# Retention encoder layer on 8 cores: sample tokens spread over blocks 2 and 3, another order in the retention steps, output projection woven into the up projection, first loads split

### What does this kernel compute?

```
proj = x @ w_in                       # q k v g | conv B, C, x | two merge gates;  (L, 11264)
q, k = rotary(q), rotary(k) / 16      # 4 heads, key dim 256, value dim 512
# retention in chunks of 64, state S carried from chunk to chunk
s = (q_c k_c^T) * decay^|i-j|;  o = s v_c + (q_c S) * decay^(i+1)
S = S * decay^64 + (k_c * decay^(63-j))^T v_c
r = (silu(g) * o / rms(o)) @ w_ret_out                       # (L, 2048) @ (2048, 1024)
u = C * x_h;  conv = w0 u[t-2] + w1 u[t-1] + w2 u[t];  c = (B * conv) @ w_conv_out
m = sigmoid(gate_ret) * r + sigmoid(gate_conv) * c
h = LayerNorm(alpha * x + m @ w_o)                           # (1024, 1024)
a, b = split(h @ w_up)                                       # (1024, 2 * 2816)
y = LayerNorm(alpha * h + (silu(a) * b) @ w_down)
# prompt: 8 x 2048 tokens from a zero state; sample: 32 x 64 tokens from a given state and conv cache
# outputs: y, the new states and the new conv caches of both
```

### What does the change do?

The sample tokens no longer all stand in block 1: block 1 has 6 prompt tiles, blocks 2 and 3 begin with one sample tile each, and all chunks have 384 tokens. The sample states then take two buffers of two streams, used by heads in turn. The modelled clock is gone: each deferred piece now has a fixed place. In a retention step k_tr comes directly after the gate, og_tr of the tile before comes after o_mm, and VectorE's work of the filler units (rotary, convolution) is held back until the state update and the gated norm are emitted. LayerNorm's second half (L), the cast (C) and the transposes (T) of a tile are placed among the units of output and up projection. At the start the first weight block and the first chunk of xT come in four pieces each in turn, the cosines in halves, and no sample states are loaded there. The arithmetic is the same.

```diff
-CHUNKS = [[(0, 256), (256, 512)], [(0, 384), (384, 384)], [(0, 384), (384, 384)]]
+CHUNKS = [[(0, 384), (384, 384)]] * NST
+SPLIT = (("p", 0, 768), ("s", 0, 128), ("p", 768, 640), ("s", 128, 128), ("p", 1408, 640))
...
-        Ss = V3(XR, 0, 8, 512, F32)
+        Ss = [V3(XR, 8192 - 8192 * i, 4, 512, F32) for i in range(2)]
...
+        held = []
+        holding = [False]
+
+        def vec_work(fn):
+            if holding[0]:
+                held.append(fn)
+            else:
+                fn()
+
+        def hold():
+            holding[0] = True
+
+        def release():
+            holding[0] = False
+            while held:
+                held.pop(0)()
...
-                g = s * TS + t * 128
-                if g < NS:
-                    row.append(dict(kind=1, x=xsm[g:g + 128, :], y=ys[g:g + 128, :], seqs=(g // 64, g // 64 + 1)))
+                if s > 0 and t == 0:
+                    r = 128 * (s - 1)
+                    row.append(dict(kind=1, x=xsm[r:r + 128, :], y=ys[r:r + 128, :], seqs=(r // 64, r // 64 + 1)))
                 else:
-                    r = g - NS
+                    r = s * TS + (t - s) * 128
                     row.append(dict(kind=0, x=xp[r:r + 128, :], y=yp[r:r + 128, :]))
...
-                                rope(s, h, which, c0, n, hold[0], hold[1])
+                                vec_work(lambda: rope(s, h, which, c0, n, hold[0], hold[1]))
...
-            later(2200, gated)
-            tick(5 if tl["kind"] else 3, 512)
+            return gated
...
-                    later(900, lambda: nxt(0))
-                    later(901, lambda: nxt(1))
+                    nxt(0)
+                    nxt(1)
...
-                            conv_part(s, c, ci, c0, n, j, hold)
+                            if j == "X":
+                                conv_part(s, c, ci, c0, n, j, hold)
+                            else:
+                                vec_work(lambda: conv_part(s, c, ci, c0, n, j, hold))
...
-                        later(1200, lambda: ln_apply(t))
-                        later(3000, lambda: h_cast(t))
...
+        def head_piece(key, i):
+            wi = BLK[key]
+            sl = wslot[0, key]
+            S.dma("pool", f"hw{i}", [(WR.ap(sl * 4096 + 1024 * i, 512, BF16), w_d[wi, :, 512 * i:512 * i + 512])],
+                  writes=[WR.cells(sl * 4096 + 1024 * i, 1024)])
+
+        def x_piece(i):
+            n = CHUNKS[0][0][1]
+            S.dma("pool", f"hx{i}", [(XT.ap(4 * n * i, 2 * n, BF16), xT_d[:, 2 * n * i:2 * n * i + 2 * n])], writes=[xc[0].c((2 * i, 2 * i + 2))])
+        key0 = W_ORDER[0][1]
+        sl0 = wfree.pop(0)
+        wnext[0] = 1
+        wslot[0, key0] = sl0
+        wleft[0, key0] = USES[key0]
+        for i in range(4):
+            head_piece(key0, i)
+            x_piece(i)
...
+            if s > 0:
+                load_Ss(s, 1)
...
-                fill = units_QK(s, h + 1) + units_V(s, h + 1) if h + 1 < H else conv
+                if h + 1 < H:
+                    qk, v = units_QK(s, h + 1), units_V(s, h + 1)
+                    fill = [qk[0:2] + v[0:1], qk[2:4], v[1:3], qk[4:6] + v[3:4], qk[6:8], v[4:6]]
+                else:
+                    fill = [conv[3 * t:3 * t + 3] for t in range(NT)]
                 for t in range(NT):
                     n1 = (h, t + 1) if t + 1 < NT else (h + 1, 0) if h + 1 < H else None
-                    nf = FILL[t] if h + 1 < H else 2
+                    hold()
                     if n1:
                         gate(s, *n1)
+                        k_tr(s, *n1)
+                    fill[t].pop(0)()
+                    gated = o_mm(s, h, t)
                     if prev:
                         og_tr(s, *prev)
-                    if n1 and n1[1] > 0:
-                        k_tr(s, *n1)
-                    fill.pop(0)()
-                    o_mm(s, h, t)
                     if n1 and (tiles[s][n1[1]]["kind"] == 1 or n1[1] == fpt[s]):
                         cast_state(s, *n1)
-                    fill.pop(0)()
-                    if n1 and n1[1] > 0:
+                    fill[t].pop(0)()
+                    if n1:
                         scores(s, *n1)
                     update(s, h, t)
-                    for _ in range(nf - 2):
-                        fill.pop(0)()
-                    if n1 and n1[1] == 0:
-                        k_tr(s, *n1)
-                        scores(s, *n1)
+                    gated()
+                    release()
+                    run(fill[t])
                     prev = (h, t)
...
-            t1 = CHUNKS[s][1][0] // 128
             mg = units_merge(s, 6, 1) + units_merge(s, 7, 1)
             O = [units_out(s, t) for t in range(NT)]
-            early = [u for t in range(t1) for u in O[t]]
-            run(mg[0:2])
-            done = 0
-            for i, u in enumerate(mg[2:]):
-                u()
-                while done < len(early) and done < (i + 1) * len(early) / 6:
-                    early[done]()
-                    done += 1
+            ups = {(j, ci): units_up(s, j, ci) for j in range(NJ) for ci in range(2)}
+            e0 = [u for j in range(NEARLY) for u in ups[j, 0]]
+
+            def L(t):
+                return lambda: ln_apply(t)
+
+            def C(t):
+                return lambda: h_cast(t)
+
+            def T(t):
+                return lambda: h_tr(t)
+            (gr6, gc6, r6, co6, gr7, gc7, r7, co7) = mg
+            run([gr6, gc6, O[0][0], r6, O[0][1], co6, L(0), O[1][0], gr7, C(0), O[1][1], gc7, L(1), O[2][0], T(0), r7, C(1), O[2][1], co7, L(2),
+                 O[3][0], T(1), O[3][1], C(2)])
             if s + 1 < NST:
                 load_xT(s + 1)
-            ups = {(j, ci): units_up(s, j, ci) for j in range(NJ) for ci in range(2)}
-            for t in range(t1, NT):
-                run(O[t])
-                if t - t1 < t1 - 1:
-                    h_tr(t - t1)
-            for t in range(min(t1 - 1, NT - t1), t1):
-                h_tr(t)
-            NEARLY = 6
-            e0 = [u for j in range(NEARLY) for u in ups[j, 0]]
-            trs = list(range(t1, NT))
-            for i, u in enumerate(e0):
-                u()
-                if trs and i >= 4 and i % 2 == 1:
-                    h_tr(trs.pop(0))
-            while trs:
-                h_tr(trs.pop(0))
+                load_Ss(s + 1, 0)
+            run([O[4][0], L(3), T(2), O[4][1], e0[0], C(3), e0[1], L(4), e0[2], e0[3], C(4), O[5][0], T(3), e0[4], O[5][1], e0[5], L(5), e0[6], T(4), e0[7], C(5)])
+            run(e0[8:-2])
+            T(5)()
+            run(e0[-2:])
```

More of the change, by code:

```diff
@@ L480, in xtile, with load_xT, load_cs, load_Ss @@
             return xTc[s][ci](kc, t * 128 - c0, t * 128 - c0 + 128)
-        def load_xT(s):
-            for ci, (c0, n) in enumerate(CHUNKS[s]):
+        def load_xT(s, which=(0, 1)):
+            for ci in which:
+                c0, n = CHUNKS[s][ci]
                 o = 8 * (s * TS + c0)
                 S.dma("pool", f"xT{ci}", [(XT.ap(16 * c0, 8 * n, BF16), xT_d[:, o:o + 8 * n])], writes=[XT.cells(16 * c0, 16 * n)])
[L487 to L493, removed]
+        def load_cs(s, ci, after=()):
+            c0, n = CHUNKS[s][ci]
+            S.dma("sp", f"cs{ci}", [(cst((0, 2), c0, c0 + n), cs_d[:, :, s * TS + c0:s * TS + c0 + n])], reads=[list(after)],
+                  writes=[cst.c((0, 2), c0, c0 + n)])
+        def load_Ss(s, h):
+            for vi in range(2):
+                q = 2 * (s - 1) + vi
+                sv = Ss[h % 2]
+                S.dma("sp", f"Ss{h % 2}{vi}", [(sv((2 * vi, 2 * vi + 2)), sret[q, h].rearrange("(two p) e -> p two e", p=128))],
+                      writes=[sv.c((2 * vi, 2 * vi + 2))])
         def load_x(s, t):
@@ L694, in update @@
                     q = tl["seqs"][vi]
[L695 to L698, removed]
+                    sv = Ss[h % 2]
+                    S.dma("sp", f"So{h % 2}{vi}", [(ss_o[q, h].rearrange("(two p) e -> p two e", p=128), sv((2 * vi, 2 * vi + 2)))],
+                          reads=[sv.c((2 * vi, 2 * vi + 2))])
+                if h + 2 < H:
+                    load_Ss(s, h + 2)
             else:
@@ L735, in conv_part @@
             ur = ubc[c % 2]
[L736 to L739, removed]
-            else:
[L741 to L749, removed]
+            nsm = 0 if s == 0 else 2
+            off = nsm * 66
+            sv = u[:, 0:132].rearrange("p (s l) -> p s l", s=2)
+            segs = []
+            if ci == 0 and nsm:
+                segs.append((lambda sh: sv[:, :, sh:sh + 64], lambda a: a[:, 0:128].rearrange("p (s l) -> p s l", s=2)))
+                segs.append((lambda sh: u[:, off + sh:off + sh + n - 128], lambda a: a[:, 128:n]))
+            else:
+                d = off + c0 - 64 * nsm
+                segs.append((lambda sh: u[:, d + sh:d + sh + n], lambda a: a))
             b = hold[j]
             if j == "X":
[L752 to L758, removed]
+                if ci == 0:
```

(42 more changed lines are left out.)

77 lines of the change are left out of this document (23 added, 54 removed).

### What does the profiler show before the change?

One profiled execution on the slowest core, in us unless ns is written; L12 is line 12 of the kernel. 1 busy time (PEld: TensorE's weight loads), 2 busy tenths in 40 slices (PEclk: granted clock), 3 DMA queues, 4 the chain that ended last, 5 costly groups with the idle time before them and its releaser, 6 DMA issues.

```text
span 1738.9 us, 27155 instructions; the slowest of 8 cores (1726.7 to 1738.9 us)
## 1 busy us (share of the span) xinstructions
PE 1607.1 (92%) x9178; PEld 882.5 (51%) x9288; DVE 786.0 (45%) x1394; ACT 462.2 (27%) x911; POOL 280.8 (16%) x505
## 2 busy tenths in 40 slices
PE   4989999997999999998999799999998899979997
PEld 2444446554555444444665366544444466546653
DVE  2556465236122665535523722266554552372226
ACT  0445521112211035453111221003555211132100
POOL 2111110113000221111010300022111101031102
PEclk9999999998999999999999899999999999989999
DMA  9987666748764576354555865457543666475531
GB/s 177 196 209 165 149 112 126 121 81 144 128 98 73 109 140 103 66 147 72 100 95 88 160 131 98 73 115 144 106 86 61 121 135 110 74 142 112 99 60 73
DMA packets 59702, 199.84 MB, mean 115 GB/s; under 512 B 6704, under 2 KB 6832, under 8 KB 59440
## 3 DMA queue, kind: packets, MB, share of 16 engines
q0 software_dynamic: 41040, 151.01, 52.4%
q1 hardware_dynamic: 18528, 47.09, 8.0%
HBM read 329.11 MB, written 19.96 MB: 201 GB/s over the span
## 4 chain that ended last, share of the span: by engine, by line
PE 81%; DVE 7%; DMA 5%; issue 4%; POOL 2%; ACT 1%; DVEq 0%; SPq 0%; POOLq 0%; another core or an unknown queue 0%; ACTq 0%
PE P L917 20%; PE P L550 11%; PE P L724 11%; PE P L803 10%; PE P L946 8%; PE P L826 7%; PE P L514 7%; DMA ss_o<-sb_xres 2%; DMA sb_W<-wb 2%; DVE sb_St L687 2%; PE P L876 2%; PE P L624 2%; PE P L678 1%; PE P L655 1%; DVE sb_og L645 1%
## 5 line engine op out<-in xcount | busy, mean ns | idle before, releaser
L917 PE MATMUL P<-sb_R,sb_W 128*128 128x384 bf16 (+2 forms) x2102 | 350.9, 330 | 30.6 <-ACT sb_R L903 30.1
L917 PEld LDWEIGHTS P<-sb_R,sb_W 128*128 128x128 bf16 x2112 | 208.1, 99 | 169.8 <-issue 35.2
L187 POOL DMA_DIRECT2D sb_W<-wb x279 | 153.7, 556 | 817.2 <-PE P L917 310.4
L550 PE MATMUL P<-sb_W,sb_xT 128*128 128x512 bf16 x1117 | 272.1, 386 | 2.2 <-issue 0.7
L724 PE MATMUL P<-sb_xT,sb_W 128*128 128x384 bf16 (+2 forms) x1144 | 201.4, 334 | 0.4
L550 PEld LDWEIGHTS P<-sb_W,sb_xT 128*128 128x128 bf16 x1152 | 112.5, 99 | 129.1 <-issue 8.5
L514 PE MATMUL P<-sb_xT,sb_W 128*128 128x384 bf16 (+2 forms) x765 | 145.5, 338 | 24.1 <-DMA sb_xT<-xT 16.2
L724 PEld LDWEIGHTS P<-sb_xT,sb_W 128*128 128x128 bf16 x1152 | 114.1, 100 | 79.4 <-issue 8.9
L819 DVE TENSOR_TENSOR sb_scr<-P,sb_scr 128x384 f32<-128x384 f32 (+2 forms) x96 | 53.5, 557 | 208.0 <-PE P L826 177.2
L826 PE MATMUL P<-sb_RA,sb_W 128*128 128x384 bf16 (+2 forms) x768 | 132.7, 326 | 0.0
L803 PE MATMUL P<-sb_xT,sb_W 128*128 128x384 bf16 (+2 forms) x761 | 131.6, 326 | 0.4
(11 more groups left out here) (81 smaller groups left out, 1690.7 us busy)
## 6 DMA issues: line engine op xcount, KB each, us to landing
sb_W<-wb POOLq DMA_DIRECT2D x279, 512.0 KB, 8.0
sb_xres<-sret SPq DMA_DIRECT2D x16, 512.0 KB, 9.7
ss_o<-sb_xres SPq DMA_DIRECT2D x16, 512.0 KB, 5.5
sb_xres<-xp SPq DMA_DIRECT2D x16, 512.0 KB, 11.7
yp<-sb_RA SPq DMA_DIRECT2D x16, 512.0 KB, 3.0
sb_lnp<-lnp SPq DMA_DIRECT2D x12, 512.0 KB, 9.9
sb_xT<-xT POOLq DMA_DIRECT2D x4, 768.0 KB, 14.9
sb_cst<-cs SPq DMA_DIRECT2D x3, 768.0 KB, 8.7
```

What stands on the lines that cost most here:

```text
L187: self.E[q].dma_start(out=o, in_=i).then_inc(self.dsem[key], 16)
L550: S.pe([(lambda kc=kc: nc.tensor.matmul(P[b][:, :], xtile(s, kc, t), ws[kc // 4][:, kc % 4, :], start=(kc == 0), stop=(kc == 7)), [wc_(s, ...
L917: S.pe([(lambda kc=kc: nc.tensor.matmul(P[b][:, 0:n], w[:, kc, ji * 128:ji * 128 + 128], hT(kc, c0, c0 + n), start=(kc == 0), stop=(kc == 7)),
```

### How fast was the old version?

| what | us |
|---|---|
| device time, median of 2 runs | 1748.69 (1735.81 and 1761.57) |
| device time of the profiled execution | 1740.15 |
| span of its slowest core (6) | 1738.9 |
| TensorE busy (matmuls) | 1607.1 (92%) |
| VectorE / ScalarE / GpSimd busy | 786.0 / 462.2 / 280.8 |
| mean granted TensorE clock, slowest core | 0.973 |

### What did the forecast say?

TensorE was taken to bound every stage, through idle time and lost clock. Gains of 45 + 24 + 10 + 20 = 99 us, less about 10, gave 1660 from 1748.7; with the profiled run at 1740, 1655 us was predicted, range 1615 to 1700.

### Faster or slower?

Run time went down by 6.7%.

The changed kernel took 1628.32 us (median of 11 runs) against 1748.35 us for the kernel before (median of 10 runs). The ratio is 0.9329, with a 95% interval of 0.9293 to 0.9365. In some runs the cores of one die show a lower granted clock and take some per cent longer (two of the 11 here, 1740.9 and 1832.3 us); ratios, intervals and ranges of runs in this text are over the other runs, while the medians are over all runs, which for the changed kernel and those of the experiments moves them by at most 1.4 us. The kernel before varies more from run to run (1735.8 to 1763.3 us over all 10) than the changed one (1626.4 to 1630.7 us), and its profiled execution, at 1740.2 us, was one of its shorter ones.

The account below looks back on a forecast made before the run.

Parts of the forecast that it names:

- Step 1: Retention in blocks 1 to 3: TensorE's waits, mainly og's transpose waiting for the gated norm, shrink by 45 us.
- Step 2: Output projection: up-projection units between tiles cut TensorE's idle time by some 24 us, with VectorE close to setting the pace.
- Step 3: Start: first loads in pieces let matmuls begin after a quarter of the data, 10 us less.
- Step 4: Clock over retention and output projection: about 40 us lost to lower clock, some 20 us given back by fewer gaps.
- Step 5: Whole kernel: new waits caused by the fixed order take back about 10 us of the gain.
- The feared course: Retention: held rotary delays masks and state updates, stopping TensorE 1.5 us in each of 72 steps; about 1790 us; slower: 0.03.

### Why the forecast of 1655 us was right in direction and range, and which steps missed

**The outcome and its main cause.** The kernel before spent 131.8 of its 1738.9 us with TensorE idle; the changed one 45.5 of 1627.5. The rest of the 111 us is 25 us less busy time, which goes with the granted clock (0.973 to 0.992 on the slowest core). Two re-orderings carry most of it. The order of the retention steps made the stretches from the down projection through the next block's retention 39.4 us shorter in two blocks together (310.7 to 290.4 and 308.3 to 289.2 us), and 41.1 us in a run of the changed kernel with the sample tiles placed as before; it also ended 11.5 us of waits in block 1. The weaving of the output projection gave 40.3 us between the same points of the work, and with it alone undone the kernel took 1665.6 us and not 1628.3, 37 us more. The remaining part is block 1 up to the merge, 31.5 us shorter: 20.0 us less idle (9.6 us of waits for the gated norm, 1.9 us for the cast of the state and 6.6 us for the sample states are gone) and 11.5 us less busy time, which can't be divided among the changes. With the sample tiles put back at the head of block 1 the changed kernel took 1649.8 us, 21.5 us more, but that run issues the state loads at 21.6 us and not at 5.8 us as the kernel before, and waits 19.4 us for them and not 6.6 us; so what moving the tiles gained over the kernel before is not shown beyond these 6.6 us. The split of the first loads gave nothing (1627.7 us without it).

**Step 1, retention: 45 us less idle. Mechanism and size right; that two halves of the cause cover for one another was not seen.** The forecast named og_tr, the transpose of the gated output, waiting for a gated norm that stands behind the rotary on VectorE. In block 2's stretch these waits were 16.0 us before, and there are none after; idle fell from 21.3 to 5.4 us there and from 21.0 to 4.6 us in block 3, 32.3 us. With the 11.5 us of waits that ended in block 1 this makes 44 us, new waits already taken off. Counted as one gain, the forecast missed that either half does nearly all of it: with the vector work no longer held back the kernel is 17 us slower, with og_tr early again 23 us, with both undone 121 us (1749.2 us, 66 waits for the norm, 86.8 us). The late og_tr gives the norm a filler and an o_mm more time. With the rotary held, the norm begins 4.0 to 4.5 us behind the start of o_mm in most steps of block 2, against 5.5 us in the steps of the kernel before that stood 2.0 us for it. One of the two is enough against most waits (1.4 us are left with the late og_tr alone, 13.3 us with the held rotary alone). A third cure was already at work in the kernel before and the forecast did not count it: its modelled clock put the norm ahead of the state update in 36 of 64 steps, which waited 4.1 us in all, against 32.2 us in the other 28. The Trainium skill (Perfetto Trace Analysis, Tensor Engine Instruction) says that VectorE, ScalarE and GpSimd are "strict FIFO"; this case's traces agree: in one step of block 2 before, the norm ran behind four rotary operations, and TensorE stood 2.00 us for it.

**Step 2, output projection: 24 us. Mechanism right, size too small.** Up-projection units between the tiles were to fill the waits for the transposed h. Idle in the three stretches was 14.9, 10.3 and 9.9 us and is 0.6, 0.8 and 0.6 us: 33 us, and 37 us of time with the clock. The forecast held back for VectorE, busy 31.6 of 52 us, as a next bound. It was none: woven with the up projection, VectorE's 58.8 us of work spread over a stretch of 149 us, and TensorE waited 1.9 us in the whole span for VectorE's part of the merge (before, 3.8 us in one wait).

**Step 3, start: 10 us for first loads in pieces. This step failed.** The forecast said itself that all of the data must still arrive, and still counted 10 us. The waits at the head, 16.2 us for xT and 6.9 us for weights, were for bytes: DMA was 0.97 busy over the first 60 us. The changed kernel waits 18.3 us for xT and 4.8 us for weights there, 23.1 us as before. With pieces TensorE began at 9.8 us and not 17.2, and reached the first transpose at 45.7 us against 44.3 us without. The forecast left out what the sample states cost in the head: it said only that moving them relieves DMA, and gave no price. The kernel before waited 6.6 us for the first four of them, 512 KB each; in the run with the sample tiles back in block 1, where they are issued later, it was 19.4 us, and with only these four loads left out 14.8 of its 21.5 us came back. That terms elsewhere were too small and covered for these 10 us is luck.

**Step 4, clock: 20 of 40 us back. Right, somewhat low.** The share of the span lost to the lower clock, 0.027 x 1738.9 = 47 us, became 0.008 x 1627.5 = 13 us on the slowest core; part of it is lost while TensorE idles anyway, and busy time fell by 25 us. In the stretches with the output projection the clock went from 0.96 and 0.97 to 1.00. The Trainium skill (TensorE: Matmul & The Clock Gate, What's actually happening) says that the gate lets the array run at 1.2 or 2.4 GHz by how busy it has been recently; the rows of the matched stretches agree as far as they go: over both kernels the clock is 0.95 to 0.99 in the stretches with 5 to 43 us of idle time, and 1.00 in those with under 1 us.

**Step 5, 10 us for new waits: about 7 us came.** Waits for weights rose from 7.5 to 11.1 us, and two new kinds of wait for VectorE make up 3.0 us. The feared course, in which the held rotary stops TensorE behind late masks and updates in each of the 72 steps (about 1790 us), did not come: TensorE's list of waits has no row for a mask or for the prompt state, and in a step of block 2 the mask (0.29 us), the update and the norm run one after the other, and the held rotary runs last.

The sum was 89 us, and the spans fell by 111. The output projection gave 9 us more than forecast and the clock 5 us; retention, net of new waits, gave 44 us and not 45 - 10 = 35; the end of the waits for sample states gave 6.6 us that had no price; the pieces gave 10 us less. That is 20 of the 22 us between the two.

**What now bounds it.** In the changed kernel the merge takes 93.60 us in each block, TensorE busy throughout at a clock of 1.00. It has 576 matmuls of 384 columns, so 162.5 ns each. The Trainium skill (TensorE: Matmul & The Clock Gate, Wait — 56ns, not 53.3ns?) gives columns / 2.4 GHz + 2.5 ns from start to start, which is 162.5 ns; the measurement agrees. What is left of idle time is some 23 us before the merge of block 1, nearly all of it waits for first loads, 10 us in the retention stretches of blocks 2 and 3, and the last 10 us behind the final matmuls.

### What carries over to other kernels?

When an engine works in program order, look at what stands in its queue ahead of the one result that the bound engine waits for, and move either the consumer later or the unhurried work behind it: here either alone kept all but 17 or 23 us of an effect of 121 us, so undoing one at a time under-states the cause, and only undoing both shows it. Look too for a cure that the old order already had: the 121 us exceed what the new order gained over it, as the old one let half of the norms run early. Before splitting a first load, read the DMA share of that window: at 0.97 the pieces only move the wait, while leaving 2 MB of loads out of it gave 15 us in a kernel that needed them there. When a run puts back one part of a change, compare its waits with those of the old kernel before calling the difference that part's gain: here it waited 19.4 us where the old kernel waited 6.6 us. Where a stage ends in a chain over several engines (LayerNorm, cast, transpose), put units of the next stage between its tiles as soon as their inputs stand.

### What was not expected of the hardware?

- In the head the clock is lower with the pieces than without: over the first 60 us the window's rows give 0.93 with them and 0.97 without, for 36.9 and 38.3 us of TensorE work; the kernel before has 1.00 there for 36.3 us. With the pieces the first three pairs of matmuls stand alone, with waits of 1.2 to 2.6 us between and behind them; with and without the pieces the first transpose comes within 1.4 us of the same time.
- A state load of 512 KB took long to land in a full queue: in the kernel with the sample tiles back in block 1, issued from 21.6 us on, the four were cast at 55.2, 62.5, 70.4 and 78.0 us, while over the kernel before the median from issue to landing was 9.7 us.
